# Conformer and gated-conv trunk layer on eight cores: earlier x rows in gate/up, taps moved into VectorE's projection gaps, SyncE and LayerNorm order

**Trace summary.** How to read it: one execution, slowest core, us unless ns; L and a number is a source line. 1 busy time by engine, 2 the same in 40 slices (tenths; PEclk the granted TensorE clock), 3 DMA queues, 4 the chain that set the end, 5 groups by cost and what they waited for, 6 DMA issues and landing times.

```text
span 3051.2 us, 44393 instructions; the slowest of 8 cores (3031.4 to 3051.2 us)
## 1 busy us (share of the span) xinstructions
PE 2784.1 (91%) x12641; PEld 1277.1 (42%) x12889; DVE 2412.0 (79%) x3662; ACT 858.3 (28%) x1540; POOL 255.1 (8%) x505
## 2 busy tenths in 40 slices
PE   6367999999998999999999999999999999989898
PEld 3123444444444444444444444444444444434445
DVE  6876797887969688796969879696978979696842
ACT  5142322223232222323222222323222232322221
POOL 2200100101010010101001010100001010100000
PEclk9778999999999999999999999999999999999999
DMA  9999456654554554554454554454455545445437
GB/s 258 164 129 188 167 153 186 181 157 153 177 156 150 178 183 159 157 175 143 161 193 152 169 183 156 149 172 160 152 186 187 158 146 188 144 143 193 151 121 256
DMA packets 293480, 513.87 MB, mean 168 GB/s; under 512 B 141580, under 2 KB 180116, under 8 KB 293241
## 3 DMA queue, kind: packets, MB, share of 16 engines
q1 hardware_dynamic: 254252, 458.97, 47.9%
q0 software_dynamic: 29760, 19.40, 5.8%
q10 hardware_dynamic: 9229, 32.64, 3.2%
HBM read 458.64 MB, written 57.54 MB: 169 GB/s over the span
## 4 chain that ended last, share of the span: by engine, by line
PE 72%; issue 8%; DMA 6%; DVE 6%; ACT 4%; SPq 1%; POOL 1%; DVEq 0%; ACTq 0%; POOLq 0%
PE ps L484 38%; PE ps L507 17%; PE ps L375 11%; PE ps L464 5%; DMA ring<-ws_gu 3%; DVE xn L1079 2%; DMA actT<-w_in 1%; DMA hnT<-xn 1%; DVE tmps L992 1%; ACT tmps L723 1%; DVE cv_ext L977 1%; ACT xn L693 1%; DVE ac L932 1%; ACT tmps L640 1%; SPq L1419 1%
## 5 line engine op out<-in xcount | busy, mean ns | idle before, releaser
L932 DVE SCALAR_TENSOR_TENSOR ac<-a_ext,pT,ac 128x512 f32<-128x512 f32 (+1 forms) x2040 | 1380.3, 730 | 9.8
L484 PE MATMUL ps<-hnT,ring 128*128 128x512 bf16 (+1 forms) x5871 | 1290.9, 380 | 103.6 <-DMA ring<-ws_gu 82.6
L484 PEld LDWEIGHTS ps<-hnT,ring 128*128 128x128 bf16 x5984 | 592.4, 99 | 795.4 <-issue 153.2
L507 PE MATMUL ps<-ring,actT 128*128 128x512 bf16 x2845 | 628.7, 379 | 3.1
L375 PE MATMUL ps<-xnT,ring 128*128 128x512 bf16 (+1 forms) x2510 | 559.7, 381 | 46.6 <-DVE cv_ext L977 40.4
L710 ACT ACTIVATE tmps<-ps 128x512 f32<-128x512 f32 (+1 forms) x374 | 216.7, 584 | 1067.2 <-PE ps L484 783.3
L507 PEld LDWEIGHTS ps<-ring,actT 128*128 128x128 bf16 x2904 | 284.2, 98 | 347.3 <-issue 8.6
L375 PEld LDWEIGHTS ps<-xnT,ring 128*128 128x128 bf16 x2560 | 254.4, 100 | 347.2 <-issue 74.4
L1089 DVE TENSOR_TENSOR actT<-ps,tmps 128x512 bf16<-128x512 f32 (+1 forms) x374 | 250.9, 671 | 105.1 <-PE ps L484 88.8
L723 ACT ACTIVATE tmps<-ps 128x512 f32<-128x512 f32 x132 | 77.0, 598 | 361.7 <-PE ps L507 361.7
L1070 DVE SCALAR_TENSOR_TENSOR x<-tmps,st,x 128x1024 f32<-128x1024 f32 x66 | 84.6, 1284 | 80.0 <-POOL st L1266 78.3
(11 more groups left out here) (93 smaller groups left out, 1381.5 us busy)
## 6 DMA issues: line engine op xcount, KB each, us to landing
ring<-ws_gu SPq DMA_DIRECT2D x374, 512.0 KB, 5.2
ring<-ws_dn SPq DMA_DIRECT2D x170, 512.0 KB, 4.7
ring<-ws_in SPq DMA_DIRECT2D x150, 512.0 KB, 3.9
y_p<-x SPq DMA_DIRECT2D x64, 512.0 KB, 4.5
x<-x_p ACTq DMA_DIRECT2D x56, 512.0 KB, 7.6
ws_gu<-w_gu POOLq DMA_DIRECT2D x22, 512.0 KB, 76.9
ring<-ws_dn SPq DMA_DIRECT2D x34, 256.0 KB, 3.4
actT<-w_in SPq DMA_DIRECT2D x6, 1024.0 KB, 17.6
```

Of the source, the lines that this page charges most:

```text
L484: ins = e.matmul(out=bank(k + half, b.N), lhsT=wv[:, dc, (j % 2) * 128:(j % 2) * 128 + 128], rhs=hnT[:, dc, 0:b.N], start=(dc == 0), stop= ...
L507: ins = e.matmul(out=bank(banks[tt]), lhsT=actT[:, fc, tt * 128:(tt + 1) * 128], rhs=sl[:, f, :], start=(fc == 0), stop=(fc == NFC - 1))
L932: e.scalar_tensor_tensor(out=acv, in0=src, scalar=pT[:, c, k:k + 1], in1=acv, op0=ALU.mult, op1=ALU.add).then_inc(dve_conv, 1)
```

**Old kernel.**

| what | value |
|---|---|
| median of 3 runs | 3134.08 us (3052.03 to 3344.29) |
| profiled execution, its own time | 3052.75 us |
| its span, slowest core | 3051.2 us (3031.4 to 3051.2 over the cores) |
| TensorE matmul busy | 2784.1 us, 91% |
| VectorE busy | 2412.0 us, 79% |
| ScalarE busy | 858.3 us, 28% |
| granted TensorE clock, mean | 0.96 |

**Reference program.**

```python
h  = x + RMSNorm_post1(Mix(RMSNorm_pre1(x)))
y  = h + RMSNorm_post2(SwiGLU(RMSNorm_pre2(h)))

def mixer(h, ...):
    p = einsum("btd,de->bte", h, w_in)                  # 1024 -> 2560
    a_val, a_gate, g_b, g_c, v = split(p, 5 x 512)
    a = a_val * sigmoid(a_gate)
    a, new_a = causal_dwconv(a, hist_a, conv_a_w)       # width 31
    a = silu(layer_norm(a + conv_a_b, ln_g, ln_b))
    u, new_b = causal_dwconv(g_c * v, hist_b, conv_b_w) # width 3
    return concat([a, g_b * u]) @ w_out, new_a, new_b

def swiglu(h, w_gate_up, w_down):                       # d_ff 2816
    g, u = split(h @ w_gate_up)
    return (silu(g) * u) @ w_down
```

**Patch.**

- ScalarE squares the x rows of block b+2 at j = 4 to 7 (was 8 to 11) and scales them at j = 9 to 12 (was 14 to 17).
- SyncE issues the x transposes after the loads of gate/up pieces 17 (row tile 0), 19 (1 and 2) and 21 (3); they stood after 15, 17, 19 and 21, one each. The first two gate/up loads of the next block now stand before its first h transpose.
- VectorE: from block 2 on `p2_chunk` has two taps between its steps (in the loop over k) where it had four, and the five taps after the last chunk are gone. Instead 8 taps are spread over the four `p1_chunk` steps and 7 over the h rows. 13 taps then remain behind gate/up, where 15 did.
- LayerNorm: ScalarE squares the convolution's result before it squares the first down half; VectorE does the LayerNorm sums before the gains of that half.
- The history of the sample block is written before its p1 chunks for the first convolution, and after them for the second.

```diff
@@ tensor_program
+            history(n2, 0)
             for c in range(4):
                 p1_chunk(n2, c)
-            history(n2)
+            history(n2, 1)
@@ scalar_program
-                    if 8 <= j < 8 + n2.TT:
-                        x_square(n2, j - 8)
-                    if 14 <= j < 14 + n2.TT:
-                        x_scale(n2, j - 14)
+                    if 4 <= j < 4 + n2.TT:
+                        x_square(n2, j - 4)
+                    if 9 <= j < 9 + n2.TT:
+                        x_scale(n2, j - 9)
@@
+            if nx is not None and not early:
+                for c in range(4):
+                    ln_square(nx, c)
             for tt in range(b.TT):
                 down_square(b, 0, tt)
             if nx is not None and not early:
-                for c in range(4):
-                    ln_square(nx, c)
                 ln_stats(nx)
@@ vector_program, p2_chunk: between() after the head and before the last step
+            def between_early(k=1):
+                if fill is not None and b.i < 2:
+                    conv(fill, k)
...
-            between()
+            between_early()
...
             for k in range(1, KB):
                 between()
...
-            between()
+            between_early()
@@ vector_program
             elif nx is not None:
                 conv(nx)
+                ln_adds(nx)
             f_gain0(b)
             if nx is not None and not early:
-                ln_adds(nx)
                 ln_var(nx)
@@
+            history(n2, 0)
             for c in range(4):
                 p1_chunk(n2, c)
                 y_row(b, c)
-            history(n2)
+                conv(n2, (1, 2, 2, 3)[c])
+            history(n2, 1)
             h_gain(nx, 0)
             h_row(nx, 0)
             h_gain(nx, 1)
+            conv(n2, 3)
             h_row(nx, 1)
             h_norm(nx, 0)
             h_gain(nx, 2)
+            conv(n2, 2)
             h_row(nx, 2)
             h_norm(nx, 1)
             h_gain(nx, 3)
+            conv(n2, 2)
             h_row(nx, 3)
             h_norm(nx, 2)
             p2_chunk(n2, 0, n2)
...
             for c in range(1, 4):
                 p2_chunk(n2, c, n2)
-            conv(n2, 5)
@@ sync_program
-                if n2 is not None and kind == "gu" and k in (15, 17, 19, 21) and (k - 15) // 2 < n2.TT:
-                    turn_x(n2, (k - 15) // 2)
+                if n2 is not None and kind == "gu" and k in (17, 19, 21):
+                    for tt in {17: (0,), 19: (1, 2), 21: (3,)}[k]:
+                        if tt < n2.TT:
+                            turn_x(n2, tt)
@@
-            turn_h(nx, 0)
             load_piece(n)
             load_piece(n + 1)
+            turn_h(nx, 0)
             turn_h(nx, 1)
```

More of the change, by code:

```diff
@@ L411, in p2_chunk, with history @@
             B.give(g, dve_p2, 5 * n + 5)
-        def history(b):
+        def history(b, which):
             if b.kind != "s":
                 return
[L417 to L420, removed]
-                for c in range(4):
[L422 to L425, removed]
+            if which == 0:
+                e.wait_ge(ld_cache, 32)
+            rows = b.nseg * (KB - 1 if which else KA - 1)
+            k = take(("hist", which))
+            for c in range(4):
+                ins = e.transpose(out=bank(k)[:, c * 128:c * 128 + rows], in_=cache_t[which][0:rows, c * 128:(c + 1) * 128],
+                                  identity=ident_f[0:rows, 0:rows])
+            ins.then_inc(pe_hist, 1)
+            B.give(k, dve_hist, 4 * which + 4)
         def tail(b, which, si):
@@ L1130, in y_row, with history @@
                                        in1=hv, op0=ALU.mult, op1=ALU.add).then_inc(dve_y, 1)
-        def history(b):
+        def history(b, which):
             if b.kind != "s":
                 return
[L1135 to L1145, removed]
+            K1, buf, gain = ((KA - 1, a_ext, 2.0), (KB - 1, cv_ext, 1.0))[which]
+            e.wait_ge(pe_hist, which + 1)
+            if which == 0:
+                p = blocks[b.i - 1]
+                e.wait_ge(dve_conv, 124 * b.i)
+                e.wait_ge(act_ta, p.tail0 + len(p.seqs))
+            else:
+                e.wait_ge(dve_y, 8 * (b.i - 1))
+            for c in range(4):
+                src = bank(bk["hist", which])[:, c * 128:c * 128 + b.nseg * K1].rearrange("p (s k) -> p s k", k=K1)
+                e.tensor_scalar(out=aview(buf, c, b, 0, K1, K1), in0=src, scalar1=gain, scalar2=None,
+                                op0=ALU.mult).then_inc(dve_hist, 1)
         b0, b1 = blocks[0], blocks[1]
```

**After the run.** Change in run time: -2.8%.

The kernel became faster. It took 2967.9 and 2970.8 us, where the kernel before took 3052.0 and 3059.0; the ratio is 0.9718, 95% interval 0.9666 to 0.977.

A forecast was written before the change was run, and what follows sets the result against it. The prediction took TensorE, busy 91% of the span, to set the time; 62.2 us of weight waits, 15 of bank waits and 4 of LayerNorm waits, together 81, brought the profiled 3,052.8 us to 2,972, range 2,940 to 3,040.

The forecast's parts named there:

- First hole: TensorE's wait for gate/up weights in each block's steady middle; all 62.2 us forecast to go.
- Second hole: TensorE's wait for VectorE to free banks in the gated-conv projection; 15 of 34.5 us forecast to go.
- LayerNorm: TensorE's wait for the LayerNorm sums, 4.9 us over the middle; about 4 us forecast to go.
- Clock: TensorE's clock, 1.00 in busy stretches and 0.98 over the middle; no loss expected.
- The opening: The kernel's first 300 us, bound by weight traffic; forecast to hardly move.
- The rival: x rows land late, ScalarE stalls, TensorE loses 5 to 10 us a block: about 3,090 us; no separate chance given.

**Why the prediction was right in its sum and wrong in one term.**

The main cause of the gain: in the kernel before, a weight load for gate/up stood in SyncE's queue behind a DMA transpose that waited for a late x row, so the ring of weight slots ran dry and TensorE stood still for about 4 us in each block (15 waits, 62.2 us); the change removes that. ScalarE's earlier squares and scales with SyncE's later x transposes alone took 2960.4 us (ratio 0.9702 to the kernel before), everything else without these two 3048.7 us (0.9981), the whole change 2967.9 and 2970.8 us (0.9718).

**The forecast.** It was 2,972 us, with a range of 2,940 to 3,040; 2967.9 and 2970.8 were measured. The terms were 62 us from these weight waits (the first hole of a block), 15 from the second hole, in which TensorE waits in the gated-conv projection for VectorE to free banks, and 4 from the waits for the LayerNorm sums. They did not all come in, and that the sum came so close is luck, as told below.

**First hole: right.** All 62.2 us of weight waits in the middle were to go, and all did; the one of 9.4 us that is left lies in the opening block. The prediction gave the gain to the early rows and to the new place of the transposes together. Each alone does it: with ScalarE's part alone the middle core (the median of the eight cores' spans) took 2954.5 us, with SyncE's part alone 2953.9, with both 2955.2. With its part alone SyncE still waits 281 us for rows. What counts is which loads stand behind the wait, and how long before their use.

**Second hole: wrong.** Taps are VectorE's instructions of the width-31 convolution; some of them stand in the projection. VectorE frees the banks with the first step of each chunk, the head; TensorE waits for the second head. The step that failed: "Two of these taps stay and two go, into gaps that VectorE has already", so that the second head comes 1.0 us sooner and 15 of 34.5 us go. The hole grew, from 2.48 to 2.97 us on the mean of all cores. The two heads did move together, from 6.55 to 5.85 us apart, 0.7 us where 1.0 was forecast: with two taps fewer between them, dependent steps wait for each other (the step behind a head starts 0.80 us after it, where a tap in between started after 0.60). But the first head came 1.24 us later. The gaps between the h rows (the rows of the residual that VectorE adds up there) were no free time: they are waits for GpSimd, which works out the row's factor, as one of them shows in the kernel before:

```profile
1607.61 1.28 DVE L1070 SCALAR_TENSOR_TENSOR x<-tmps,st,x 128x1024 f32<-128x1024 f32 x1 [2.08 <-POOL st L1266]
```

Taps beside GpSimd's steps make these longer, 0.57 us becoming 0.79 to 0.86 and 0.22 becoming up to 0.47. With the seven taps taken out from between the h rows GpSimd was back at 0.57 us, the first head came 1.25 us sooner, the hole was 1.67 us, and the kernel took 2927.2 us, ratio 0.9582 (0.956 to 0.9604), clearly below the change as made. One thing the moved taps did give was not in the forecast: VectorE is through with the projection sooner, and gate/up's waits for it fell from 7.9 to 0.4 us a core, which about pays for the longer hole. The Trainium skill, "GPSIMD Engine Reference", section Key points, says that GpSimd shares its SBUF interfaces with VectorE and contends with VectorE instructions that have two SBUF inputs. A tap reads the padded rows and the running sum, both in SBUF, and this trace agrees.

**LayerNorm: right.** 0.33 us a block was there, 0 is there now.

**What these other parts are worth together.** The prediction had 19 us for them (15 and 4). The slowest core shows nothing of it, but the middle core took 2939.8 us with the whole change and 2955.2 with the earlier rows and later transposes alone: 15.4 us, though not by the way that was forecast. With the taps in their old places and the rest as changed it took 2945.3 us, so most of these 15.4 us come with the LayerNorm order, the order of the first loads or the history, which were not tried one by one.

**Clock: mis-sized.** The prediction expected no loss and counted no gain. There is one. Before, the granted clock (as a share of 2.4 GHz) was 0.70 to 0.77 in the 5 to 7 us behind the holes read and 1.00 elsewhere; over the middle it was 0.98, and on core 0 it is 1.00 now. The median block (of all cores) went from 174.33 to 167.39 us, by 6.9, while the holes account for 3.7 to 4.7 of it (6.6 and 7.6 us of holes in two blocks read before, 2.9 in one after). The rest, over 2 us a block, is matmuls at a fuller clock: the last 96 matmuls of gate/up, behind the first hole, took 22.6 us before on the mean of 79 blocks over all cores, and 20.8 is their share of the unbroken 352 in 76.14 us. The Trainium skill, "TensorE: Matmul & The Clock Gate", section What's actually happening, says that the array's clock falls to half after idling, from 2.4 to 1.2 GHz. A mean of 0.70 to 0.77 behind a hole, between 0.5 and 1.00, agrees with that.

**The opening: right, but what came behind it was not foreseen.** It "should hardly move", and the first down stage began at 312.4 us before and at 312.0 after on the slowest cores. But on two cores the clock was low for 200 us from then on. One of them (columns: stretch, length, TensorE busy and matmuls, granted clock, DMA share, GB/s):

```profile
300.00:400.00 100.00, 98.20 (x364) 0.79 0.46 149
400.00:500.00 100.00, 100.00 (x425) 0.91 0.59 174
500.00:600.00 100.00, 97.05 (x439) 0.98 0.52 154
```

These two took 2960.9 and 2966.3 us, the other six 2932 to 2942. The middle core gained 100.9 us, the slowest 84.9: the sum of 81 looks better than it was, since the clock's gift, the failed term and this loss nearly cancel. The second of the two runs of the changed kernel has a clock as low on four cores; of the runs of the other kernels, the one before included, some have such a pair of cores and many have none. Its cause was not tried and stays open, and so does the 5.5 us by which the kernel with the old tap places is longer than the whole change on the middle core.

**The rival.** Late x rows at j = 4 were to hold up ScalarE with the gates behind it. In the middle blocks that did not happen: no wait of TensorE for a gate goes back to them. In the opening block something close to it did, once: ScalarE stood 17.12 us ahead of scaling a row, until an earlier transpose had let go of its buffer, with four gates behind it, and TensorE waited 5.0 us for a gate; the kernel before had no such wait there.

```profile
276.63 1.15 ACT L607 ACTIVATE xn<-x,st 128x1024 bf16<-128x1024 f32 x1 [17.12 <-DMA xnT<-xn]
```

**What to carry to other kernels.**

In a queue that issues in order, look at what stands behind each wait, not at how long the wait is: moving a waiting transfer past the load that is needed next, or making its data earlier, each removed the whole hole, while 281 us of waiting in the same queue cost nothing. A gap of an engine that ends with a wait for GpSimd is not free to fill with two-input VectorE work. Fill gaps that end with ScalarE or TensorE (eight taps in such gaps of the projection's first chunks left the first head where it was, 38.3 us after the projection's start), and look at the length of GpSimd's steps afterwards. Price a TensorE hole with the slow stretch behind it, here 1.7 us for 24 matmuls where it came. And look at the middle core beside the slowest: 15 us of gain stood there that two cores with a low clock hid.

**What the runs showed of the hardware.**

- Holes of 2.4 us were already enough for a slow stretch behind them (24 matmuls in over 6 us, where 5.34 is the full rate), but not every time, and the length of the hole alone does not decide it. With the second hole at 2.5 us in the mean and the hole in gate/up in the same block, the stretch came 68 times in 96; with the hole in gate/up gone it came 34 times in 93 (earlier rows and later transposes), 34 in 92 and 36 in 95 (either alone). At 3.0 us it came 55 times in 96 with the hole in gate/up and 24 in 98 without. It came 8 times in 99 at 2.5 us with the whole change but the old tap places, and 3 in 104 at 1.81 us.
- Two cores of one die ran the matmuls of the first down stage (120 of them) in 31.68 us where the other six cores took 26.06 us, without any idle time between them.
- Seven taps of 0.7 us on VectorE, between the h rows, lengthened a chain through GpSimd by 1.25 us, though GpSimd is busy less than a tenth of the span.
